# A decoder layer on 8 cores: conditioning steps, the scaling of the systems, and the tail's norms and stores are rearranged

**Trace summary.** One profiled execution on the slowest core, in us unless ns is written; L12 is line 12 of the kernel. 1 busy time (PEld: TensorE's weight loads), 2 busy tenths in 40 slices (PEclk: granted clock), 3 DMA queues, 4 the chain that ended last, 5 costly groups with the idle time before them and its releaser, 6 DMA issues. The chain is left out here.

```text
span 738.4 us, 13680 instructions; the slowest of 8 cores (722.8 to 738.4 us)
## 1 busy us (share of the span) xinstructions
PE 637.9 (86%) x5667; PEld 533.0 (72%) x5667; DVE 363.6 (49%) x613; ACT 253.0 (34%) x462; POOL 107.3 (15%) x79
## 2 busy tenths in 40 slices
PE   0669799988899959999998999886889969999993
PEld 0315478966666748777887888665679959999993
DVE  3447997436744599982000444346442554444102
ACT  4254234446445326435211222355430014333001
POOL 0011122341322151211211000005320000000000
PEclk9958989689999979999998999999999969999998
DMA  8995575112755838765941948369836799887301
GB/s 247 279 321 205 199 230 174 58 34 79 210 144 148 243 126 223 227 176 120 307 177 57 334 135 260 118 203 319 275 116 195 260 320 346 301 278 266 127 2 29
DMA packets 74768, 145.28 MB, mean 197 GB/s; under 512 B 20945, under 2 KB 40785, under 8 KB 74578
## 3 DMA queue, kind: packets, MB, share of 16 engines
q1 hardware_dynamic: 74706, 144.41, 62.2%
HBM read 123.28 MB, written 20.58 MB: 195 GB/s over the span
## 5 line engine op out<-in xcount | busy, mean ns | idle before, releaser
L1136 PE MATMUL prep_ps_s<-h_hi,h_w_hi 128*128 128x512 f32 x256 | 108.3, 423 | 13.5 <-ACT prep_stage L826 10.3
L1136 PE MATMUL prep_ps_s<-h_hi,h_w_lo 128*128 128x512 f32 x256 | 103.3, 403 | 0.0
L1136 PE MATMUL prep_ps_s<-h_lo,h_w_hi 128*128 128x512 f32 x256 | 103.1, 403 | 0.0
L1136 PEld LDWEIGHTS prep_ps_s<-h_hi,h_w_hi 128*128 128x128 f32 x256 | 49.4, 193 | 29.8 <-ACT prep_stage L826 11.4
L2075 PE MATMUL tail_ps_b<-tail_h,weights_ring 128*128 128x130 f32 x544 | 62.5, 278 | 0.0
L2075 PEld LDWEIGHTS tail_ps_b<-tail_h,weights_ring 128*128 128x128 f32 x544 | 62.4, 194 | 0.0
L927 POOL TENSOR_TENSOR h_w_lo<-h_raw,h_w_hi 128x1024 fp32r<-128x1024 f32 x15 | 38.1, 2539 | 139.3 <-ACT h_w_hi L806 139.3
L1136 PEld LDWEIGHTS prep_ps_s<-h_hi,h_w_lo 128*128 128x128 f32 x256 | 49.3, 193 | 12.1
L1136 PEld LDWEIGHTS prep_ps_s<-h_lo,h_w_hi 128*128 128x128 f32 x256 | 49.5, 193 | 10.3
L2038 DVE SCALAR_TENSOR_TENSOR tail_u<-tail_ps_b,tail_taps,tail_u 128x128 f32<-128x128 f32 x88 | 30.9, 351 | 41.7 <-ACT tail_u L1982 40.1
L997 DVE SCALAR_TENSOR_TENSOR prep_stage<-prep_ps_s,prep_taps,prep_stage 128x511 f32<-128x511 f32 (+2 forms) x48 | 35.9, 748 | 11.9 <-ACT prep_stage L818 6.2
(11 more groups left out here) (280 smaller groups left out, 1128.8 us busy)
## 6 DMA issues: line engine op xcount, KB each, us to landing
weights_ring<-w_tail_dram SPq DMA_DIRECT2D x79, 512.0 KB, 7.6
table<-w_ada_dram SPq DMA_DIRECT2D x48, 512.0 KB, 13.2
early<-w_tail_dram SPq DMA_DIRECT2D x29, 512.0 KB, 11.3
h_raw<-w_in_dram SPq DMA_DIRECT2D x24, 514.0 KB, 6.4
proj_dram<-prep_stage SPq DMA_DIRECT2D x32, 256.0 KB, 4.2
tables_dram<-table SPq DMA_DIRECT2D x32, 256.0 KB, 4.6
table<-tables_dram SPq DMA_DIRECT2D x16, 512.0 KB, 6.8
table<-proj_dram SPq DMA_DIRECT2D x12, 512.0 KB, 4.9
```

Source lines behind the costliest of these rows:

```text
L1136: mm = pe.matmul(ps[half][:], w, h, start=q == 0 and i == 0, stop=q == KD - 1 and i == 2)
```

**Timings so far.**

| what | value |
|---|---|
| time, median of 3 runs | 740.18 us (738.8 to 758.93) |
| profiled execution: its time, span of the slowest core (core 0) | 739.75 us, 738.4 us |
| spans of the 8 cores | 722.8 to 738.4 us |
| PE, DVE, ACT, POOL busy | 86%, 49%, 34%, 15% of the span |
| granted TensorE clock, share of full, 88 to 93 and 93 to 97 us | 0.68, 0.55 |
| the same, 262 to 270 and 270 to 280 us | 0.83, 0.63 |
| the same, 591 to 601, 601 to 606 and 606 to 610 us | 0.70, 0.50, 0.68 |
| DMA share and rate, 610 to 640 us | 0.96, 330 GB/s |
| VectorE: the scaling by column (2,048 elements); a tail norm's reciprocal | 3.89 us; 0.97 us |
| ScalarE table load ahead of each of the tail's two square roots | 1.28 us each |

**Task.**

```python
mod = (c_act @ w_ada[l] + b_ada[l])[:, None, :]
shift1, scale1, gate1, shift2, scale2, gate2 = jnp.split(mod, 6, axis=-1)
h = modulate(rmsnorm(x, norm1_w[l]), shift1, scale1)      # h * (1 + scale) + shift
proj = h @ w_in[l]                                        # stick-breaking q,k,v; DeltaNet q,k,v,z,b,a; gates
dn_qkv = jax.nn.silu(causal_dwconv(dn_qkv, dn_conv_w[l]))
# inside gated_delta_rule, for each chunk of 64 positions and each of 8 heads:
L = jnp.where(strict, jnp.einsum("bhnid,bhnjd->bhnij", kb, kc) * decay, 0.0)
T = lax.linalg.triangular_solve(eye + L, eye, left_side=True, lower=True, unit_diagonal=True)
...
merged = gate_a * (o_a @ w_proj_sb[l]) + gate_b * (o_b @ w_proj_dn[l])
x = x + gate1 * (merged @ w_out[l])
h2 = modulate(rmsnorm(x, norm2_w[l]), shift2, scale2)
u = causal_dwconv(h2 @ w_ffn_in[l], ffn_conv_w[l]) + ffn_conv_b[l]
u_gate, u_up = jnp.split(u, 2, axis=-1)
x = x + gate2 * ((jax.nn.silu(u_gate) * u_up) @ w_ffn_out[l])
return rmsnorm(x, final_norm_w)
```

**Modification.** It has four parts.

- `project_a`: two conditioning steps stand ahead of the first convolution where there were six; four steps follow the fifth convolution and two the sixth, so that the sum stays 24. ScalarE evacuates the first block before it splits the third block's weights.
- `prepare`: the scaling of the systems on VectorE (two multiplications by row, one by column) is split around 8 dense units, in which one convolution falls; GpSimd's scaling of the cross blocks moves from there to the twelfth solving step.
- `tail`, norms: ScalarE multiplies x2 by its scale and writes the masked shift, so that VectorE's 16 operations after the reciprocal become 6 wider ones; the square roots' tables are loaded ahead by a small square root; the last norm's weight is applied by ScalarE and its product with the reciprocal takes 2 operations and not 8; the output is stored in 2 transfers and not 8.
- `tail`, conditioning: the 8 steps move from the output products to the up products, and the last 4 of their loads with them.

```diff
...
     ph = Scope(nc, "pa")
-    LATER = (6, 4, 4, 4, 4, 2, 0, 0, 0)
+    LATER = (2, 4, 4, 4, 4, 4, 2, 0, 0)
     GROUPS = (1, 0, 2, 3, 4)
     A_SLOTS = KD
     EARLY_N, FIRST_LAG = 3, 2
...
             act.wait_ge(mm_done, n)
             if n >= B_K + 2:
                 act.wait_ge(out_done, n - 2)
-            if n == B_K:
-                split(n + 2)
             act.activation(stage[:, s, cols], ps[s][:, cols], ACT.Copy, scale=taps[:, n, 3:4]).then_inc(scaled, 1)
-            if n > B_K and n + 2 <= N:
+            if n + 2 <= N:
                 split(n + 2)
             act.wait_ge(conv, 3 * n)
             if n < B_Q:
...
 BLOCK = CHUNK // 2
 SOLVE_TICKS = 76
 STAGES = 3
+CROSS_AT = 12
 VALUE_FIRST, VALUE_GAP = 1, 3
 SOLVE_WAIT = 18
 T_SLOTS = 8
...
     side("ship", "intra", TILES - 1)
     side("solve_start")
     dense(SOLVE_WAIT)
-    side("solve_scale")
+    side("scale", 0)
+    side("scale", 1)
+    dense(KD)
+    side("scale", 2)
     dense(KD)
     h, after = 0, VALUE_FIRST
...
                     pool.wait_ge(r_zeroed, r_half + 1)
                     pool.memset(inv[quadrants[2 * r_half + 1], :, 0:BLOCK], 0.0).then_inc(r_zeroed, 1)
                 pool.wait_ge(r_zeroed, 3)
-            elif kind == "solve_scale":
+            elif kind == "solve" and index[0] == CROSS_AT:
                 pool.wait_ge(ld_s, 16)
                 pool.wait_ge(solve_step, 1)
                 by_row = by_sys[:, BLOCK:CHUNK].unsqueeze(1).to_broadcast([P, BLOCK, BLOCK])
...
                 for half in range(2):
                     unit = r[:, half].rearrange("p c i -> p (c i)")[:, 0:BLOCK * BLOCK:BLOCK + 1]
                     then(dve.memset(unit, 1.0), solve_step)
-            elif kind == "solve_scale":
+            elif kind == "scale" and index[0] < 2:
+                half, = index
                 dve.wait_ge(ld_s, 16)
                 dve.wait_ge(st_q, 16)
-                for half in range(2):
-                    at = slice(half * BLOCK, (half + 1) * BLOCK)
-                    by_row = by_sys[:, at].unsqueeze(1).to_broadcast([P, BLOCK, BLOCK])
-                    then(dve.tensor_tensor(diag[:, half], lt[:, at, at], by_row, ALU.mult), solve_step)
+                at = slice(half * BLOCK, (half + 1) * BLOCK)
+                by_row = by_sys[:, at].unsqueeze(1).to_broadcast([P, BLOCK, BLOCK])
+                then(dve.tensor_tensor(diag[:, half], lt[:, at, at], by_row, ALU.mult), solve_step)
+            elif kind == "scale":
                 by_col = rn_sys[:].rearrange("p (g j) -> p g j", g=2).unsqueeze(3).to_broadcast([P, 2, BLOCK, BLOCK])
                 then(dve.tensor_tensor(diag, diag, by_col, ALU.mult), solve_step)
             elif kind == "solve":
...
     taps = ph.sb("taps", [P, 2 * KF, W_EXTRA])
     u = ph.sb("u", [P, 4, OWN])
     y = g.table[:, A_SLOTS:A_SLOTS + 3].rearrange("p s n -> p (s n)")[:, 0:KF * OWN].rearrange("p (k n) -> p k n", k=KF)
+    y_end = KF * OWN
+    scaled_x = g.table[:, A_SLOTS:A_SLOTS + 4].rearrange("p s n -> p (s n)")[:, y_end:y_end + KD * W].rearrange("p (k n) -> p k n", k=KD)
     x3 = ph.sb("x3", [P, KD, OWN])
+    H2_GROUPS = (slice(0, 2), slice(2, 4), slice(4, KD))
     wa, acc = g.table, ph.sb("acc", [P, D])
     ld_a, ada_done, cols_done, gate_done = ph.sems("ld_a", A_SLOTS), ph.sem("ada_done"), ph.sem("cols_done"), ph.sem("gate_done")
     BANKS = 6
...
     part_done, merged_done, x2_done, sq_done, ss_done = (
         ph.sem(n) for n in ("part_done", "merged_done", "x2_done", "sq_done", "ss_done"))
     std_done, rstd_done, normed, h2_done = (ph.sem(n) for n in ("std_done", "rstd_done", "normed", "h2_done"))
+    shift_done, x2s_done, table_set, x3s_done = (ph.sem(n) for n in ("shift_done", "x2s_done", "table_set", "x3s_done"))
     scaled, conv, silu_done, y_done = (ph.sem(n) for n in ("scaled", "conv", "silu_done", "y_done"))
     x3_done, sq3_done, ss3_done, std3_done, rstd3_done, out_done = (
         ph.sem(n) for n in ("x3_done", "sq3_done", "ss3_done", "std3_done", "rstd3_done", "out_done"))
...
     @block.sync
     def _(sp):
+        def load_a(k):
+            if k >= A_SLOTS:
+                sp.wait_ge(ada_done, k - A_SLOTS + 1)
+            sp.dma_start(wa[:, k % A_SLOTS], d["w_ada"][5, k // 4][:, k % 4]).then_inc(ld_a[k % A_SLOTS], 16)
         sp.dma_start(x_own[:], d["xT"].rearrange("k p n -> p k n")[:, :, T0:S]).then_inc(ld_x, 16)
         sp.dma_start(mask[:], d["mask"][:, T0:S]).then_inc(ld_mask, 16)
         sp.dma_start(taps[:], d["ffn_taps"]).then_inc(ld_taps, 16)
...
             sp.wait_ge(*multiplied(c - RING_T))
             load_chunk(sp, g, d, c)
-            k = c - N_OWN - RING_T
-            if k < KD:
-                if k >= A_SLOTS:
-                    sp.wait_ge(ada_done, k - A_SLOTS + 1)
-                sp.dma_start(wa[:, k % A_SLOTS], d["w_ada"][5, k // 4][:, k % 4]).then_inc(ld_a[k % A_SLOTS], 16)
-        for m in range(KD):
-            sp.wait_ge(out_done, m + 1)
-            sp.dma_start(d["out"][m], x3[:, m]).then_inc(g.out_stored, 16)
-        sp.wait_ge(g.out_stored, 16 * KD)
+            if c - N_OWN - RING_T < A_SLOTS:
+                load_a(c - N_OWN - RING_T)
+            kind, index, _ = WEIGHTS[c - RING_T]
+            if kind == "up" and index % 2 == 0 and A_SLOTS <= index // 2 - 3 < KD:
+                load_a(index // 2 - 3)
+        for half in range(2):
+            sp.wait_ge(out_done, half + 1)
+            ms = slice(half * KD // 2, (half + 1) * KD // 2)
+            sp.dma_start(d["out"][ms].rearrange("m p n -> p m n"), x3[:, ms]).then_inc(g.out_stored, 16)
+        sp.wait_ge(g.out_stored, 16 * 2)
     @block.scalar
     def _(act):
+        act.activation(std[:, 0:1], g.eps[:], ACT.Sqrt).then_inc(table_set, 1)
+        act.wait_ge(ld_mask, 16)
+        for k in range(KD):
+            act.activation(h2[:, k], mask[:], ACT.Copy, scale=g.mod[:, 3 * KD + k:3 * KD + k + 1]).then_inc(shift_done, 1)
         for m in range(KD):
             act.wait_ge(x2_done, m + 1)
             act.activation(sq[:, m], x2[:, m], ACT.Square).then_inc(sq_done, 1)
+            act.activation(scaled_x[:, m], x2[:, m], ACT.Copy, scale=g.mod[:, 4 * KD + m:4 * KD + m + 1]).then_inc(x2s_done, 1)
+        act.wait_ge(table_set, 1)
         act.wait_ge(ss_done, 1)
         act.activation(std[:], ps_ss[:, 0:W], ACT.Sqrt, scale=1.0 / D, bias=g.eps[:]).then_inc(std_done, 1)
         act.wait_ge(ld_taps, 16)
...
             if i % 2:
                 act.wait_ge(conv, 2 * i)
                 act.activation(u[:, (i - 1) % 4], u[:, (i - 1) % 4], ACT.Silu).then_inc(silu_done, 1)
+        act.activation(std3[:, 0:1], g.eps[:], ACT.Sqrt).then_inc(table_set, 1)
         for m in range(KD):
             act.wait_ge(x3_done, m + 1)
             act.activation(sq[:, m, 0:OWN], x3[:, m], ACT.Square).then_inc(sq3_done, 1)
+            act.wait_ge(sq3_done, m + 1)
+            act.activation(x3[:, m], x3[:, m], ACT.Copy, scale=g.small["norms"][:, 2 * KD + m:2 * KD + m + 1]).then_inc(x3s_done, 1)
+        act.wait_ge(table_set, 2)
         act.wait_ge(ss3_done, 1)
         act.activation(std3[:], ps_ss3[:, 0:OWN], ACT.Sqrt, scale=1.0 / D, bias=g.eps[:]).then_inc(std3_done, 1)
...
                         dve.tensor_tensor(merged[:, m], part[:, m % 2, 0], part[:, m % 2, 1], ALU.add).then_inc(merged_done, 1)
         dve.wait_ge(ld_x, 16)
         for m in range(KD):
-            condition(m)
             dve.wait_ge(mm_done, OUT + m + 1)
             dve.scalar_tensor_tensor(x2[:, m], out_of(OUT + m), g.mod[:, 2 * KD + m:2 * KD + m + 1], x_own[:, m],
                                      ALU.mult, ALU.add).then_inc(x2_done, 1)
         dve.wait_ge(std_done, 1)
         dve.reciprocal(rstd[:], std[:]).then_inc(rstd_done, 1)
         dve.wait_ge(rstd_done, 1)
-        dve.wait_ge(ld_mask, 16)
-        for k in range(KD):
-            dve.scalar_tensor_tensor(h2[:, k], x2[:, k], g.mod[:, 4 * KD + k:4 * KD + k + 1], rstd[:], ALU.mult, ALU.mult)\
+        dve.wait_ge(shift_done, KD)
+        dve.wait_ge(x2s_done, KD)
+        for i, ks in enumerate(H2_GROUPS):
+            count = ks.stop - ks.start
+            dve.tensor_tensor(scaled_x[:, ks], scaled_x[:, ks], rstd[:].unsqueeze(1).to_broadcast([P, count, W]), ALU.mult)\
                .then_inc(normed, 1)
-            dve.wait_ge(normed, k + 1)
-            dve.scalar_tensor_tensor(h2[:, k], mask[:], g.mod[:, 3 * KD + k:3 * KD + k + 1], h2[:, k], ALU.mult, ALU.add)\
-               .then_inc(h2_done, 1)
+            dve.wait_ge(normed, i + 1)
+            dve.tensor_tensor(h2[:, ks], h2[:, ks], scaled_x[:, ks], ALU.add).then_inc(h2_done, count)
         for i in range(2 * KF):
             dve.wait_ge(scaled, i + 1)
             for back in (1, 2):
...
                 dve.wait_ge(conv, 2 * i + 2)
                 dve.wait_ge(silu_done, i // 2 + 1)
                 dve.tensor_tensor(y[:, i // 2], u[:, (i - 1) % 4], u[:, i % 4], ALU.mult).then_inc(y_done, 1)
```

(10 more changed lines are left out.)

**Forecast.** TensorE was taken to bound the kernel except where it waits for VectorE's queue; 11 us in the tail, 5 plus 1 at the scaling and 1 to 2 at the first convolution made 18 to 19, so 721.5 us, range 714 to 730.

**After the run.** Faster: a run takes 1.0% less time than it did.

The changed kernel is about 1% faster than the kernel before: the ratio of their times is 0.9895, with a 95% interval of 0.9855 to 0.9935, which is 7.8 us (4.8 to 10.7) of 740. The profiled execution took 732.39 us, and its slowest core, core 3, 731.1 us. The plain median of the four runs, 742.32 us, counts two runs (752.25 and 784.29 us) in which cores of a die had a lower granted clock; the ratio leaves such runs out.

A forecast was written before the change was run, and what follows sets the result against it.

The forecast's parts named there:

- the tail: From the last output product to the kernel's end: gap, first up product and end together save 11 us.
- the second projection: At the scaling, TensorE's 7.70 us wait mostly goes: net 5 us, and 1 for a clock that falls less.
- the postponed conditioning steps: Ahead of the first convolution, first projection: TensorE's 5.74 us wait shrinks by about 4; 1 to 2 us kept.
- the danger: First projection: VectorE's last steps (132.93) are only postponed and the columns need them, so only 1 to 2 us kept.
- the gap ahead of the up products: Tail: with conditioning steps gone, TensorE is released near 594.7 and not 600.87 us, saving 6.2 us.
- the pace and clock of the first of them: First up product, 4.42 us at the paired operations' pace and half a clock, loses about 2 us more.
- the end: Kernel's end: table load (1.28), half the last multiplications (0.7), six store issues (3.67, partly overlapped) leave: about 3 us.
- 1 for the clock: Second projection: a granted clock that falls less saves 1 us beside the net 5 us at the scaling.
- what it gives back: Second projection: GpSimd's scaling, moved into a stage where VectorE is nearly full, costs 1 or 2 us.
- strongest way to a slower kernel: Up products: four more loads and an earlier consumer empty the ring; with delayed convolutions, 745 us; slower by over 2%: 0.03.

**Why the change gave 1% and not 2.5%.**

The forecast was 721.5 us, 714 to 730, from 11 us in the tail, 6 in the second projection and 1 to 2 in the first. The changed kernel was 7.8 us faster (ratio 0.9895, 0.9855 to 0.9935) where 18 to 19 had been forecast. The direction was right. The main cause of the measured gain is the tail, whose part of the change alone made the kernel 5.5 us faster (ratio 0.9926, 0.9900 to 0.9953). Of the shortfall of 10 to 11 us, the first projection has 5 to 7 us, since the change cost time there and didn't give any; the tail has about 5 and the second projection 2 to 3.

**The step that failed: the postponed conditioning steps.** The prediction said that TensorE's wait of 5.7 us ahead of the third block of the first projection would shrink by about 4 us. It named the danger, that the last of VectorE's steps are only postponed and that the columns need them, took 2 to 3 us off for it and kept 1 to 2 us of gain. The wait did shrink, to 2.1 us, but with the old distribution put back and ScalarE's new order kept it was 3.6 us, so that the postponed steps gave only 1.4 us of it.

The steps feed sums that TensorE turns into columns, and these short matmuls stand in TensorE's queue between two blocks of products. A group of sums takes eight steps. Before, the 16th step stood behind VectorE's third convolution and the 24th behind its fifth, and each group was ready when TensorE came to it. With four steps less ahead of the first convolution, the 16th and the 24th stand one convolution later, and everything behind the columns waits for them: 4.8 and 1.9 us on the slowest core, 3.0 to 5.4 and 1.6 to 1.9 on all. The clock falls during the wait, too: the short matmuls of one group took 3.6 us behind it at a granted clock of 0.50, and 1.8 us where nothing had been waited for. On the slowest core that is 6.7 us of waits and 3.3 us of slower columns for 3.6 us saved at the third block.

With this part of the change alone (the new distribution and ScalarE's new order) the kernel before became 3.8 us slower (ratio 1.0051, 1.0006 to 1.0095) and its first projection went from 92.0 to 95.5 us. With the old distribution put back into the changed kernel, the first projection took 91.9 us and the kernel 728.7 us (ratio 0.9806, 0.9737 to 0.9875). With the new distribution kept and the columns turned one block later, it took 89.9 us and the kernel 725.6 to 729.6 us (ratio 0.9784, 0.9714 to 0.9853). This last run shows the cause: the postponement itself is harmless as long as TensorE doesn't reach the columns too early. The stage was 2 to 3 us shorter than in the three kernels with the old distribution and ScalarE's new order (91.9 to 93.2 us); that the kernel is faster than they are is not shown. Either way the kernel takes about 728 us, within the forecast range of 714 to 730. The prediction knew that the columns need the steps, but priced it without looking where each group's columns stand in TensorE's queue.

**The tail: right in mechanism, too large.** The forecast had 6.2 us for the gap ahead of the up products, 2 for the pace and clock of the first of them, and 3 for the end. Measured were 3.6, 1.5 and 1.3 us (medians of the cores).
- The gap was read from the slowest core, where it was 9.7 us because the loads of `w_ada` landed late there. The median of the cores was 8.0. After the change it is 4.4 us on every core and not the 3.5 that was forecast, because the matmuls that sum the squares take 1.8 us in TensorE's queue behind the last output product, and the square root can't start before they end.
- The forecast took the first up product to last 4.42 us, but the row that it read is cut at 605 us and holds 13 of the product's 16 instructions. The whole took 5.29 us before and 3.8 to 4.3 after, which is 1.0 to 1.5 us less.
- The end was to lose a table load of 1.28 us, but in the kernel before that load ran beside those same matmuls (1.95 us): from the last residual to the square root it took 2.01 us before and 1.84 after. (The Trainium skill, page "ScalarE: Activation LUTs", section "What ACT_TABLE_LOAD costs", gives 1283 ns for the load and about 1380 ns for a drain. The trace agrees with the load, 1.28 us; of a drain it shows nothing: the square root began 0.02 us behind the load, and the load 0.02 us behind the last square.) The multiplications gave 0.9 us (2.19 to 1.29). From the last multiplication to the end of the span it took 7.3 us with eight stores and 7.1 with two on every core, so the six issues that fell away gave 0.2 us, where about 1 had been forecast.
- The clock was won back in part: in the first 20 us of the up products it was granted at 0.50 for 3.3 to 6.5 us, core by core, where it had been for 6.1 to 9.1.

**The second projection: right in kind, too large.** The forecast was 5 us and 1 for the clock; the stage became 2.9 us shorter in the change, 3.9 shorter with the conditioning steps put back and 4.5 shorter with the columns turned later. The forecast started from a wait of 7.7 us at the scaling, that of the slowest core; the median of the cores was 6.4 us, and about 2 stayed. It named GpSimd's scaling beside VectorE's two multiplications by row (4.56 us); the one by column (3.89 us) had GpSimd beside it too, and took 2.28 without. The split of VectorE's scaling gives most of the gain: without it the stage took 2.8 us longer, and 1.8 longer than in the changed kernel. GpSimd's scaling, moved to the twelfth solving step, gives back what it takes: TensorE waits 2.5 us there on every core, since VectorE's small operations end only when GpSimd's operation beside them does, within 0.03 us (three operations that take 0.21 us alone took 1.67, 1.66 and 1.28, the first beside the low part of the weights, the others beside the two moved multiplications). With GpSimd's work back at its old place the stage took 0 to 1.6 us longer than in the three kernels with the move, so that the move's worth is not shown. The prediction had 1 or 2 us for what it gives back, and it was 2.5.

The Trainium skill, page "SBUF — State Buffer", section "Who interferes with whom", says that a VectorE instruction with two inputs in SBUF contends with a GpSimd instruction that reads SBUF, and that one with at most one input there, outside the 2-port modes, doesn't. By that rule the trace agrees: the convolution's part that reads `prep_tail` and `prep_stage`, both in SBUF, took 2.37 us beside a GpSimd operation of 2.38 us and 0.21 us without one, and the part that reads PSUM took 0.75 us in both cases.

**What didn't come.** The prediction's strongest way to a slower kernel, 745 us, was that the ring of weights would run empty beside the conditioning loads. It never did: TensorE didn't wait for a transfer in the up products on any core, though four loads of 512 KB moved into them, and their stage became shorter.

The parts measured alone don't add up exactly: 5.5 us from the tail and -3.8 from the first part leave 6 us for the second projection, whose stage shows about 4 (240 to 242 us in three kernels with the old code, 236 to 237 in three with the new). The intervals of the three ratios are wide enough for this, and the stages that the change doesn't touch differ by more than 4 us (154.8 to 159.2) from one kernel's profile to another's.

**What to carry to other kernels.**

Before work is postponed on an engine that isn't the bottleneck, list who consumes each piece and where that consumer stands in the bottleneck engine's queue: here one group of short matmuls that waited 4.8 us for late sums held up all products behind it. If the work is postponed, move the consumer with it. Size a gap from all the cores and not from the slowest one alone, and take a table load or a store issue off the sum only if nothing else ends later beside it.

**What the runs showed of the hardware that was not expected.**

- VectorE operations on one to three columns that take 0.21 us alone took 1.28 to 2.37 us while GpSimd was computing, in the changed kernel, and ended within 0.03 us of its operation, and one on 509 to 511 columns, with one of its inputs in PSUM, took 0.75 us in both cases.
- GpSimd pays beside VectorE's wide operations: its subtraction for the low part of the weights, 2.38 us alone, took 4.38 us beside VectorE's multiplication by column and its first small operation in the kernel before, and 4.20 us in the kernel with the scaling not split, where VectorE's multiplication had begun first and took no longer than alone (2.29 us).
- Between the last multiplication and the end of the span lay 7.1 us with 512 KB stored in two transfers and 7.3 us with eight, on every core.
- A shorter gap ahead of the up products (4.4 us for 8.0) left a shorter stretch of the lower clock behind it, but not none: 3.3 to 6.5 us for 6.1 to 9.1.
